# An encoder block on one core: squares summed in array quarters, four other edits to the order of work

**Trace summary.** One profiled execution on the slowest core, in us unless ns is written; L12 is line 12 of the kernel. 1 busy time (PEld: TensorE's weight loads), 2 busy tenths in 40 slices (PEclk: granted clock), 3 DMA queues, 4 the chain that ended last, 5 costly groups with the idle time before them and its releaser, 6 DMA issues.

```text
span 840.5 us, 14630 instructions
## 1 busy us (share of the span) xinstructions
PE 784.3 (93%) x5815; PEld 636.3 (76%) x5815; DVE 346.1 (41%) x757; ACT 239.7 (29%) x418; POOL 310.9 (37%) x352
## 2 busy tenths in 40 slices
PE   4999999999999999999999999998999999988784
PEld 4878888888988887778888887886777777756551
DVE  5466653275475484325522623363221111221136
ACT  4333332211211468632222446331011111110012
POOL 2845335442152244143542353333333333322111
PEclk9999999999999999999999999999999999999998
DMA  9844762402202232265478255679999999999965
GB/s 251 158 92 83 231 145 51 101 1 51 51 1 52 51 101 51 51 141 164 96 152 228 72 174 177 250 270 338 378 387 383 394 394 385 390 382 380 391 267 231
DMA packets 74348, 166.96 MB, mean 199 GB/s; under 512 B 18838, under 2 KB 46310, under 8 KB 66344
## 3 DMA queue, kind: packets, MB, share of 16 engines
q1 hardware_dynamic: 65856, 150.66, 56.8%
q0 software_dynamic: 5392, 9.61, 3.4%
q10 hardware_dynamic: 3032, 5.74, 2.1%
HBM read 157.31 MB, written 16.97 MB: 207 GB/s over the span
## 4 chain that ended last, share of the span: by engine, by line
PE 62%; DMA 25%; DVE 4%; POOL 3%; ACT 2%; issue 2%; SPq 1%; POOLq 0%; DVEq 0%; ACTq 0%
PE bank L1054 15%; PE bank L1061 13%; DMA arena<-in_w_exp_up 13%; PE bank L1063 12%; PE bank L1062 12%; DMA ring<-in_w_exp_up 8%; PE bank L1402 3%; PE bank L1412 1%; DMA arena<-y_half 1%; POOL w_low L858 1%; DMA hT<-h_rows,rt 1%; PE bank L1363 1%; PE bank L1101 1%; DMA ring<-in_w_up_b 1%; PE bank L1389 1%
## 5 line engine op out<-in xcount | busy, mean ns | idle before, releaser
L858 POOL TENSOR_TENSOR ring_low<-ring,w_high 128x512 fp32r<-128x512 f32 (+1 forms) x64 | 83.7, 1308 | 123.3 <-ACT w_high L1494 119.3
L1061 PE MATMUL bank<-h_hi,w_high 128*128 128x512 f32 x296 | 122.6, 414 | 1.5 <-ACT arena L1608 0.9
L1062 PE MATMUL bank<-h_lo,w_high 128*128 128x512 f32 x296 | 115.8, 391 | 0.0
L1402 PEld LDWEIGHTS bank<-arena,hT 128*64 128x64 f32 x1728 | 97.8, 137 | 21.8 <-issue 12.7
L1402 PE MATMUL bank<-arena,hT 128*64 128x128 f32 x1728 | 101.6, 275 | 5.6 <-DMA arena<-in_w_exp_up 4.8
L858 POOL TENSOR_TENSOR w_low<-ring,w_high 128x512 fp32r<-128x512 f32 x56 | 74.5, 1330 | 65.0 <-ACT w_high L1494 60.9
L2112 DVE SCALAR_TENSOR_TENSOR rt<-rt,bank 128x128 f32<-128x128 f32 x32 | 9.2, 288 | 176.4 <-ACT rt L1709 176.4
L1494 ACT ACTIVATE w_high<-ring 128x2048 fp32r<-128x2048 f32 (+1 forms) x32 | 58.8, 1838 | 54.0 <-PE bank L1063 32.8
L1061 PEld LDWEIGHTS bank<-h_hi,w_high 128*128 128x128 f32 x296 | 55.8, 188 | 14.4 <-issue 2.8
L1063 PE MATMUL bank<-h_hi,ring_low 128*128 128x512 f32 x168 | 66.1, 394 | 0.0
L1062 PEld LDWEIGHTS bank<-h_lo,w_high 128*128 128x128 f32 x296 | 55.8, 188 | 9.4
(11 more groups left out here) (319 smaller groups left out, 1402.8 us busy)
## 6 DMA issues: line engine op xcount, KB each, us to landing
arena<-in_w_exp_gate SPq DMA_DIRECT2D x27, 1024.0 KB, 11.7
arena<-in_w_exp_up SPq DMA_DIRECT2D x27, 1024.0 KB, 17.0
arena<-in_w_exp_down SPq DMA_DIRECT2D x27, 1024.0 KB, 19.4
ring<-in_w_in SPq DMA_DIRECT2D x33, 512.0 KB, 6.6
ring<-in_w_exp_gate SPq DMA_DIRECT2D x5, 1024.0 KB, 11.8
ring<-in_w_exp_up SPq DMA_DIRECT2D x5, 1024.0 KB, 16.8
ring<-in_w_exp_down SPq DMA_DIRECT2D x5, 1024.0 KB, 19.6
xres<-in_x SPq DMA_DIRECT2D x8, 512.0 KB, 7.5
```

The lines of the kernel that those rows point to most:

```text
L858: after(pool.tensor_tensor(low, full, high, ALU.subtract), w_lo if kk == KD - 2 else step["pool"])
L1061: pe.matmul(o, l_hi, r_hi, start=(n == 0), stop=False)
L1062: pe.matmul(o, l_hi, r_lo, start=False, stop=False)
L1402: ins = pe.matmul(bank[CAP * half:CAP * half + CAP, 1, P * n:P * n + P], xgT[:, x, kk, :], w[:, kk, P * half:P * half + P], start=(kk == 0 ...
```

**Timings so far.**

- median of 3 runs: 840.86 us (840.21 to 841.26)
- the profiled execution: 842.41 us, span 840.5 us
- PE busy: 784.3 us, 93%
- DVE, ACT, POOL busy: 346.1, 239.7, 310.9 us
- chain that ended last: PE 62%, DMA 25%, DVE 4%, POOL 3%, ACT 2%
- HBM read, written: 157.31 MB, 16.97 MB

**Task.**

```python
h = rmsnorm(x, g)                        # x * rsqrt(mean(x*x) + EPS) * g
proj = h @ w_in                          # [A: q|k|v] [B: q|k|v|z|a|b] [gate_A|gate_B]
ya = swa_sink_attention(...)             # windows of 128 keys, 8 heads
qkv = silu(causal_depthwise_conv(concat([q, k, v]), conv_w))      # 12 tiles of 128 channels
q = q * rsqrt(sum(q*q over the 128 channels of a head) + EPS) * 128 ** -0.5
k = k * rsqrt(sum(k*k over the 128 channels of a head) + EPS)
yb = gated_deltanet(...)                 # output times norm_g * silu(z)
x += (sigmoid(ga) * (ya @ w_up_a) + sigmoid(gb) * (yb @ w_up_b)) @ w_out
x += softmax((rmsnorm(x) @ w_cq) @ (rmsnorm(mem) @ w_ck).T / sqrt(128)) @ (m @ w_cv) @ w_co
x += sum over 32 experts e of combine[:, e] * (silu(t @ w_gate[e]) * (t @ w_up[e])) @ w_down[e]
```

**Modification.**

1. The eight `ss` jobs become two jobs `ss` of four tiles each, behind conv 6 and conv 10, and two jobs `st`, behind conv 7 and conv 11. In `ss` the stationary operand is 32 columns of ones, the moving operand the 128x512 tile of squares, and tile q goes to quarter q of the bank. VectorE copies the bank out, and `st` turns the rows back to columns with four columns of the identity. The squares get six buffers. The wait for `small_in` moves to `bias`.
2. `said` names conv 1, 3, 5, 7, 9 for the parts of chunks 3 to 7, which were at conv 2, 4, 6, 8, 10. The two GpSimd memsets, the gain and the products of z(0,*) with the gain move from the z jobs to conv 1.
3. The roots of the row tiles are taken as 1 + 1 + 2 tiles instead of 2 + 2, and GpSimd's low part of the first chunk in four pieces instead of two.
4. `gb(7)` moves ahead of the four `pt(3, *)`.
5. `xp(2,0)` and `xp(3,0)` are emptied by VectorE instead of ScalarE. `xp(3,1)` moves behind `co(0,1)` and `xv(3)` behind `hT ffn (0,0)`; the low part of the last `co` chunk moves from `xp(3,1)` to `xs(3,1)`, where its high part stands too.

```diff
-        if i >= 3 and i - 3 < 8:
-            jobs.append(("ss", i - 3))
+        if i in (6, 10):
+            jobs.append(("ss", i // 10))
+        if i in (7, 11):
+            jobs.append(("st", i // 11))
...
-    jobs += pt[1] + ... + pt[2] + [("gb", 5), ("pv", 2), ("gb", 6)]
-    jobs += pt[3] + [("hT", "mem", t, q) for t in range(NM) for q in range(2)] + [("gb", 7), ("pv", 3)]
+    jobs += pt[1] + ... + pt[2] + [("gb", 5), ("pv", 2), ("gb", 6), ("gb", 7)]
+    jobs += pt[3] + [("hT", "mem", t, q) for t in range(NM) for q in range(2)] + [("pv", 3)]
...
-    jobs += [..., ("co", 0, 0), ("xv", 2), ("xp", 3, 1), ("co", 1, 0), ("xv", 3), ("co", 0, 1)]
+    jobs += [..., ("co", 0, 0), ("xv", 2), ("co", 1, 0), ("co", 0, 1), ("xp", 3, 1)]
-    jobs += [turn[0][0], ("co", 1, 1), turn[0][1], ...]
+    jobs += [turn[0][0], ("xv", 3), ("co", 1, 1), turn[0][1], ...]
...
+COPIED_BY_DVE = (("xp", 2, 0), ("xp", 3, 0))
...
-    said = {..., ("co", 512): ("xp", 3, 1)}
+    said = {..., ("co", 512): ("xs", 3, 1)}
+    for n in range(2, 7):
+        said["w_in", C_BQ + 256 * n if n < 6 else C_BZ + 256] = ("conv", 2 * n - 3)
...
-    high_at = {("xs", 3, 1) if job == ("xp", 3, 1) else job: m for job, m in split_at.items()}
+    high_at = split_at
...
-        conv_y, conv_th, conv_sq = gate_a[:, 0:2, :], gate_a[:, 2:4, :], gate_a[:, 4:6, :]
+        conv_sq = [gate_a[:, 4, :], gate_a[:, 5, :]] + [aqT[:, n, :] for n in range(4)]
+        ss_rows = [akT, av[:, :, :].rearrange("p i t -> p (i t)")]
...
-            for half, ready in enumerate((lead_hi, w_hi)):
+            for n in range(4):
+                s = slice(n * CHUNK_W // 4, (n + 1) * CHUNK_W // 4)
+                pool.wait_ge((lead_hi, w_hi)[n // 2], 1)
...
-                if job == ("z", 0, 0):
+                if job == ("conv", 1):
                     pool.wait_ge(squared, NT)
                     after(pool.memset(bias[:, :, :], -BIG), cleared)
...
+                for c in {("conv", 1): (0, 1), ("z", 1, 0): (0,), ("z", 1, 1): (1,)}.get(job, ()):
...
                 if k == "ss":
+                    half = job[1]
+                    pe.wait_ge(sq_ready, 4 * half + 4)
+                    for q in range(4):
+                        ins = pe.matmul(o[32 * q:32 * q + 32, :], const(K_ONES)[:, 0:32], conv_sq[(4 * half + q) % 6], start=True, stop=True)
+                    return ins
+                if k == "st":
+                    job_empty(pe, ("ss", job[1]))
                     for t in range(NT):
-                        ins = sums(o[:, t:t + 1], [(conv_sq[:, i % 2, t * P:(t + 1) * P], const(K_ONES)[:, 0:1])])
+                        ins = sums(o[:, 4 * t:4 * t + 4], [(ss_rows[job[1]][:, t * P:(t + 1) * P], ident[:, 0:P:32])])
...
-                        if i >= 2:
-                            job_done(act, ("ss", i - 2))
+                        if i >= 6:
+                            job_done(act, ("ss", 0))
...
-            for t in range(0, NT, 2):
-                rms(t, 2)
+            for t, count in ((0, 1), (1, 1), (2, 2)):
+                rms(t, count)
...
                 if k == "ss":
-                    after(nc.vector.tensor_copy(ss_qk[:, 4 * c:4 * c + 4], o[:, 0:NT]), e)
+                    after(nc.vector.tensor_copy(ss_rows[c], o), e)
+                if k == "st":
+                    after(nc.vector.tensor_copy(ss_qk[:, 16 * c:16 * c + 16].rearrange("p (q t) -> p t q", t=NT), o[:, 0:16].rearrange("p (t q) -> p t q", t=NT)), e)
...
+                if job in COPIED_BY_DVE:
+                    job_done(dve, ("xw", job[1] - 2))
+                    after(nc.vector.tensor_copy(probT[job[1] % 2][:, 0:2, :, :].rearrange("p h m t -> p (h m) t"), oh4), e)
```

More of the change, by code:

```diff
@@ L166, in job_order @@
     jobs += sc[0] + [("gb", 0)] + sc[1] + [("gb", 1), ("gb", 2)] + pt[0] + sc[2] + [("gb", 3), ("pv", 0)]
-    jobs += pt[1] + sc[3] + [("gb", 4)] + [("ty", c) for c in range(NT)] + [("pv", 1)] + pt[2] + [("gb", 5), ("pv", 2), ("gb", 6)]
-    jobs += pt[3] + [("hT", "mem", t, q) for t in range(NM) for q in range(2)] + [("gb", 7), ("pv", 3)]
+    jobs += pt[1] + sc[3] + [("gb", 4)] + [("ty", c) for c in range(NT)] + [("pv", 1)] + pt[2] + [("gb", 5), ("pv", 2), ("gb", 6), ("gb", 7)]
+    jobs += pt[3] + [("hT", "mem", t, q) for t in range(NM) for q in range(2)] + [("pv", 3)]
     jobs += [("cv", 0), ("cv", 1)]
@@ L213, in emptied_by @@
         return None
+    if job in COPIED_BY_DVE:
+        return "dve"
     return "act" if job[0] in ON_ACT or job[:2] == ("hT", "ffn") else "dve"
@@ L873, in _ @@
             lead = chunk(split_chunks[0])
-            for half, ready in enumerate((lead_hi, w_hi)):
-                s = slice(half * CHUNK_W // 2, (half + 1) * CHUNK_W // 2)
-                pool.wait_ge(ready, 1)
-                after(pool.tensor_tensor(w_low[:, 0, s], lead[:, s], w_high[:, 0, s].bitcast(F32), ALU.subtract), w_lo if half else step["pool"])
+            for n in range(4):
+                s = slice(n * CHUNK_W // 4, (n + 1) * CHUNK_W // 4)
+                pool.wait_ge((lead_hi, w_hi)[n // 2], 1)
+                after(pool.tensor_tensor(w_low[:, 0, s], lead[:, s], w_high[:, 0, s].bitcast(F32), ALU.subtract), w_lo if n == 3 else step["pool"])
             for t in range(NT):
@@ L897, in _ @@
                     after(pool.tensor_tensor(s, s, per_a_head(t, 2, s.shape[2]), ALU.mult), prob_ready)
-                if k == "z":
-                    pool.wait_ge(z_ready, 2 * job[1] + c + 1)
-                    z = zs[:, 2 * c:2 * c + 2, 2 * job[1]:2 * job[1] + 2, :]
+                for c in {("conv", 1): (0, 1), ("z", 1, 0): (0,), ("z", 1, 1): (1,)}.get(job, ()):
+                    half = int(k == "z")
+                    pool.wait_ge(z_ready, 2 * half + c + 1)
+                    z = zs[:, 2 * c:2 * c + 2, 2 * half:2 * half + 2, :]
                     gains = gain_b.rearrange("p (o l) -> p o l", o=1).to_broadcast([P, 2, P])
@@ L1668, in _ @@
                         after(ins, e if i else step["act"])
-                if k == "xp":
+                if k == "xp" and mine:
                     if job[1] >= 2:
-                        job_done(act, ("xv" if c else "xw", job[1] - 2))
+                        job_done(act, ("xv", job[1] - 2))
                     copy(probT[job[1] % 2][:, 2 * c:2 * c + 2, :, :].rearrange("p h m t -> p (h m) t"), oh4, e)
@@ L1768, in _ @@
             after(nc.vector.memset(one, 1.0))
-            for t in range(0, NT, 2):
-                rms(t, 2)
+            for t, count in ((0, 1), (1, 1), (2, 2)):
+                rms(t, count)
                 if t == 0:
                     dve.wait_ge(first_in, FIRST)
-                for tile in (t, t + 1):
+                for tile in range(t, t + count):
                     after(ts(diag[:, tile], ident, rstd[:, tile:tile + 1], None, ALU.mult), diag_ready)
```

16 lines of the change are left out of this document (7 added, 9 removed).

**Effect.** Run time went down by 0.63%.

| | before | changed |
|---|---|---|
| median of 5 runs each, same chip | 841.26 us (840.21 to 842.38) | 836.0 us (833.63 to 837.42) |
| ratio | | 0.9937, interval 0.9922 to 0.9951 |
| span of the profiled execution | 840.5 us | 834.2 us |

The change is faster by 5.3 us, where 4.5 was forecast, and 836.0 stands 0.4 from the 836.4 on record, which was reckoned from 840.86. The total is right. The terms are less so, and the profile shows it.

The account below looks back on a forecast made before the run. TensorE was taken as the bound until about 560 us, then the weight stream, which follows it. 3.3 + 0.6 - 0.7 + 1.5 - 0.2 = 4.5 us off 840.86 gave 836.4; range 833.8 to 840.1.

Parts of the forecast that it names:

- Squares in quarters: Between the convolutions: eight jobs costing 7.5 us become two quarter and two turning jobs costing 4.2; 3.3 us won.
- Rival (d): Between the convolutions: quarter products don't overlap, so the kernel is 1.0 us slower than before, 841.9; chance 0.06.
- High parts earlier: At the convolutions: the earlier split costs zero, and the 0.6 us wait before convolution 2 goes; 0.6 won.
- The start: First tiles' roots and GpSimd's first low part: VectorE's chain ends later, delaying z(0,1); 0.7 us lost, range 0.6 to 1.3.
- gb(7): Before ub(0): first up-projection chunk loads 4.7 us sooner, ending TensorE's wait; 1.5 us won, bounds 1.0 to 1.5.
- Cross attention: Copies on VectorE and earlier low part against a new wait before xv(3): 0.2 us lost; bounds 1.0 won, 1.2 lost.
- Balance: -0.9 - 0.9 + 1.9: Cross attention: VectorE copies save 0.9 us, the early low part 0.9, the xv(3) wait costs 1.9; 0.1 more, 0.2 lost.
- What lies behind buffer 4: From buffer 4's load to the end: the weight stream moves as a whole, so this stretch changes by 0.
- the front: The part before about 560 us, where TensorE is the bound: 4.5 us won, all of it counted at the end.
- rival (b): Bad ends: start loses 1.3 us, cross attention 1.2, quarters win 2.6; 2.2 won, 838.7; chance 0.21 together with (e).
- Rival (c): Behind buffer 4: the weight stream sets its own end and the front's gain waits there; 840.3; chance 0.09.

Follow-up runs that it names:

- experiment 8: Changed kernel with the squares summed as before, in eight jobs of four one-column products: 839.55 us, ratio 0.9991 to the kernel before.
- experiment 12: Changed kernel with GpSimd's first low part in two pieces as before, roots still 1 + 1 + 2: 836.96 us, ratio 0.9953 to the kernel before.
- experiment 7: Changed kernel with xp(3,1) ahead of co(0,1) and roots of 1 + 3 tiles: 833.32 us, ratio 0.9913 to the kernel before.
- experiment 5: The kernel before, profiled once more with no edit: 278.4 us from buffer 4's load to the end, instead of 280.3.

**Why the prediction was right, and where it was not.**

- **Squares in quarters**: right. 1.00 a job, 3.36 us from the one profile and 3.33 from experiment 8, against 3.3. Rival (d), quarter products that do not overlap, is out.
- **High parts earlier**: right. No wait is left, and without it the waits are 1.67 and 0.94. The stretch to the logit job shrank by 4.3 in all, 0.4 more than counted; 0.24 of that lies around the wait before 46.11, which cost 0.84 (28.48 us from z(0,1) to the job behind convolution 3, now 27.64) and not the 0.60 that the list shows. The working took these 0.24 off the length of a convolution and forgot them in what the wait is worth.
- **The start**: the count of VectorE's instructions was right (two per piece), and its chain came out 0.3 later, not 0.7. The step behind it failed. "Behind them VectorE works without a gap up to the last low part of h, for which job z(0,1) waits" no longer held: z(0,1) waited for TensorE itself, which had been idle for 3.3 us and then worked at half clock until about 23 us. Lost 1.3 to 1.6 in the two profiles of the changed kernel, not 0.7, and from 0.1 to 1.8 over all eight profiles with this order of roots.
- **gb(7)**: right as a mechanism; 1.35 to 1.8 in the trace against 1.5. The medians do not resolve it.
- **Cross attention**: the wait was right, 1.84 against 1.9. "Balance: -0.9 - 0.9 + 1.9" was wrong twice. The copies on VectorE and the early low part brought -0.7 and -0.4 instead of -0.9 and -0.9, since waits of 0.8 for an exponential, 0.4 for a copy and 0.5 for a low part took their place (2.8 us of old waits became 1.7 of new ones, beside the 1.8). And the fall of the clock, for which the balance has no term, added 1.5. Lost 2.2, not 0.2, and outside its bound of 1.2.
- **What lies behind buffer 4** was put at nothing. It brought 1 us (second profiles) to 3.6 (first ones). Two us of the latter are the longer wait and the fall of the clock at 586 in the first profile of before. They do not belong to that kernel: experiment 12, a variant of the changed one, waits 1.5 us for the gather and falls at 584. What remains is seen at two places: no or a shorter wait for the first gather, and the last gather of y,

```profile
815.63 10.88 DMA arena<-y_half
```

```profile
813.70 9.16 DMA arena<-y_half
```

the first row before again, the second changed, both from the chain. But the second profile of the changed kernel has 9.98 there and experiment 7 has 11.32. The changed kernel and its variants take 276.3 to 278.5 us behind buffer 4 in twelve profiles, 277.3 in the mean, and the 278.4 of experiment 5 lies inside that. So no run shows that the change wins anything there. It was not tried.

So the forecast of 836.4 hit 836.0 in part by luck: it overrated the front by 2 us, and a like amount appears behind buffer 4 and in the scatter of the medians. By mechanism the front is nearer to rival (b), which had 2.2 won, with 1.3 lost at the start and 1.2 in cross attention, though the quarters were not slow as it had them. Rival (c), a stream that does not follow, is out: over the twelve profiles of the changed kernel and its variants the load of buffer 4 moved by 7 us (552.93 to 559.77), and the end stayed 276.3 to 278.5 us behind it.

The Trainium skill, TensorE: Matmul & The Clock Gate, "HAM oscillation — how this bites in real kernels", tells of a kernel in which TensorE waits for a load at every step, falls back to its slow clock in the wait and starts the next step slow, each time anew. The traces here agree in kind: the fall cost 1.5 us behind a wait of 1.84, and behind one of 3.29 two us held 10 records instead of 20. They do not show that it comes at every wait: behind the one of 1.8 us it came in five profiles of eight.

**What to carry to other kernels.**

A wait of TensorE can have two prices: the wait, and the clock behind it. A stage that is started earlier but ends when it did before gives its engine one long wait in place of a short one, and that can cost more than it brings. Where a copy is what a TensorE job waits for, look at what stands ahead of the copy on its own engine: one job's place moved the load behind it by 3 us. And a total that comes out right does not prove its terms; landmarks in the trace, compared stretch by stretch, do.

**What the runs showed of the hardware.**

Four products of 32 output rows by 512 columns in four quarters took 1.00 us, where one full product of that width takes 0.94. Going to quarters and back cost little: the product ahead of the quarter job had 0.32 us to itself instead of 0.23, and the first one behind it 0.33, as it had behind the old job of one-column products. After a wait of 1.8 us in the same place the clock fell in five profiles of eight. And z(0,1) moved by 1.9 us between two kernels that are alike up to there: in one VectorE's last root instruction started at 12.62, ahead of GpSimd's first piece at 12.94, in the other the piece started at 11.80, ahead of the root instruction of 11.99, which was held for 1.11.
